# Expert results summed per token by accumulating scatters, and the split of the attention weights moved to ScalarE and VectorE

**Profile.** One profiled execution on the slowest core, in us unless ns is written; L12 is line 12 of the kernel. 1 busy time (PEld: TensorE's weight loads), 2 busy tenths in 40 slices (PEclk: granted clock), 3 DMA queues, 4 the chain that ended last, 5 costly groups with the idle time before them and its releaser, 6 DMA issues. The chain is left out here.

```text
span 2694.3 us, 37926 instructions
## 1 busy us (share of the span) xinstructions
PE 2414.8 (90%) x11818; PEld 1859.6 (69%) x11819; DVE 1609.2 (60%) x1609; ACT 1239.2 (46%) x1771; POOL 467.0 (17%) x475
## 2 busy tenths in 40 slices
PE   5998998999999599999998899579999999999930
PEld 3886575575675487878786688468888888888820
DVE  2567847748657445454543444567577855668839
ACT  3334745736657423232322222136566744657624
POOL 0112002001000252535351110011101111111132
PEclk9999999999999899999999899679999999999975
DMA  7322031040220445555553544168778966779897
GB/s 249 117 98 79 25 105 46 29 115 21 63 75 5 156 152 187 155 181 155 177 165 117 164 151 155 41 238 331 309 284 315 399 257 249 272 280 401 340 359 318
DMA packets 226343, 493.91 MB, mean 183 GB/s; under 512 B 20226, under 2 KB 136962, under 8 KB 200643
## 3 DMA queue, kind: packets, MB, share of 16 engines
q1 hardware_dynamic: 186036, 357.00, 37.1%
q0 software_dynamic: 28832, 103.82, 11.3%
q10 hardware_dynamic: 11376, 31.86, 3.0%
HBM read 408.22 MB, written 84.41 MB: 183 GB/s over the span
## 5 line engine op out<-in xcount | busy, mean ns | idle before, releaser
L1711 DVE TENSOR_TENSOR moe_low<-moe_raw,moe_high 128x2048 fp32r<-128x2048 f32 x192 | 431.2, 2287 | 77.4 <-ACT moe_high L1812 77.4
L1812 ACT CAST moe_high<-moe_raw 128x2048 fp32r<-128x2048 f32 x192 | 357.3, 1910 | 52.6 <-issue 36.8
L905 DVE TENSOR_TENSOR_SCAN att_prod<-att_stay,att_prod,all_causal 128x512 f32<-128x512 f32 x192 | 243.6, 1325 | 37.2 <-ACT att_stay L801 36.8
L1020 PE MATMUL mix_gate_ps<-mix_hT_high,mix_wg_high 128*128 128x512 f32 x512 | 200.9, 392 | 36.0 <-DVE mix_hT_low L1130 24.7
L810 ACT COPY att_prodT<-att_turned 128x512 f32<-128x512 f32 (+3 forms) x320 | 153.8, 530 | 116.6 <-PE att_turned L712 116.3
L1021 PE MATMUL mix_gate_ps<-mix_hT_low,mix_wg_high 128*128 128x512 f32 x512 | 199.9, 390 | 0.0
L1022 PE MATMUL mix_gate_ps<-mix_hT_high,mix_wg_low 128*128 128x512 f32 x512 | 199.8, 390 | 0.0
L1159 DVE TENSOR_TENSOR mix_gate<-mix_gate,mix_branch_ps 128x512 f32<-128x512 f32 x64 | 43.9, 686 | 237.8 <-PE mix_branch_ps L1022 237.8
L712 PE MATMUL att_turned<-all_ident,att_prod 128*128 128x128 f32 x1088 | 159.5, 284 | 10.4 <-DVE att_prod L905 10.1
L712 PEld LDWEIGHTS att_turned<-all_ident,att_prod 128*128 128x128 f32 x1088 | 117.6, 142 | 66.9 <-issue 36.9
L801 ACT ACTIVATE att_stay<-att_z 128x512 f32<-128x512 f32 (+3 forms) x320 | 157.3, 558 | 4.0 <-PE att_z L700 3.9
(11 more groups left out here) (288 smaller groups left out, 5508.4 us busy)
## 6 DMA issues: line engine op xcount, KB each, us to landing
moe_raw<-in_w_exp_gate SPq DMA_DIRECT2D x64, 1024.0 KB, 7.3
moe_raw<-in_w_exp_up SPq DMA_DIRECT2D x64, 1024.0 KB, 8.8
moe_raw<-in_w_exp_down SPq DMA_DIRECT2D x64, 1024.0 KB, 7.7
mix_raw_g<-in_w_in SPq DMA_DIRECT2D x64, 512.0 KB, 4.0
att_x<-hT_rows SPq DMA_DIRECT2D x100, 256.0 KB, 3.2
y_rows<-moe_y ACTq DMA_DIRECT2D x44, 512.0 KB, 8.1
mix_raw_mod<-in_w_ada POOLq DMA_DIRECT2D x32, 512.0 KB, 5.2
y_rows<-moe_zero SPq DMA_DIRECT2D x21, 512.0 KB, 7.1
```

The lines of the kernel that those rows point to most:

```text
L905: dve.tensor_tensor_scan(prod[:, n % PROD_RING, h, 0:m * P], stay[:, n % 2, h, 0:m * P], mask, start, ALU.mult, ALU.max).then_inc(prod_don ...
L1020: pe.matmul(to, w[0][:, k], x[0][:, k], start=(k == 0), stop=False)
L1711: eng.tensor_tensor(low[:, c], raw[:, c], high[:, c].bitcast(F32), ALU.subtract).then_inc(low_done[c], 1)
L1812: act.copy(high[:, c], raw[:, c]).then_inc(high_done[c], 1)
```

**Timings so far.**

| | before |
|---|---|
| median of 3 runs | 2695.21 us |
| profiled execution: its time, its span | 2696.49 us, 2694.3 us |
| busy in the span: TensorE, its weight load | 2414.8 us, 1859.6 us |
| busy in the span: VectorE, ScalarE, GpSimd | 1609.2 us, 1239.2 us, 467.0 us |
| 1770 to 2580 us (experts): TensorE busy, granted clock, DMA share | 797.62 us, 0.99, 0.81 |
| 2594.06 to 2607.37 us: VectorE busy, GpSimd busy | 0.00 us, 9.60 us |
| 2607.37 to 2694.30 us: TensorE busy, VectorE busy, DMA share | 0.00 us, 80.33 us, 0.84 |

**Reference program.**

```python
def hierarchical_moe(h, w_rg, b_rg, w_re, b_re, w_gate, w_up, w_down):
    ...   # top-1 of 4 groups, then top-2 of 8 experts in it
    combine = p_group[:, None] * jax.nn.softmax(top_val, axis=-1)
    expert_id = gsel * EXPERTS_PER_GROUP + top_idx
    ...   # slots sorted by expert; slot_tok, slot_w: token and weight of each
    def expert_block(args):
        xb, e = args
        return (jax.nn.silu(xb @ w_gate[e]) * (xb @ w_up[e])) @ w_down[e]
    ys = lax.map(expert_block, (xs, block_e)).reshape(n_slots, d)
    out = jnp.zeros((n, d), t.dtype).at[slot_tok].add(ys * slot_w[:, None].astype(t.dtype))
    return out.reshape(b, s, d)

x = x + gate1 * hybrid_mixer(modulate(rms_norm(x, norm1_g), shift1, scale1), ...)
x = x + gate2 * hierarchical_moe(modulate(rms_norm(x, norm2_g), shift2, scale2), ...)
return rms_norm(x, norm_f_g)
```

**Modification.** In attention the next pair's weights are loaded into three buffers by SyncE, and ScalarE and VectorE split them at steps 14, 17 and 20 of the 40 of a pass. SyncE also writes zeros into `sum_dram`, a row per token and spare rows. Dispatch writes the 4096 weights to DRAM and makes a table of destination rows. In the expert loop GpSimd gathers each block's weights, VectorE multiplies them into the hidden activations, and GpSimd scatters each result with an accumulating transfer into the token's row, each scatter after the one before it has landed. The load of `x2` for 12 of the 16 final tiles is issued at the end of the expert stage, into the buffer of the raw expert weights. The final stage loads one summed row per token.

```diff
@@ -592,24 +594,6 @@
             return slice(HD * h, HD * (h + 1))
-        @block.gpsimd
-        def _(pool):
-            pool.sem_inc(w_high, 3)
-            pool.sem_inc(w_low, 3)
-            with pool.Fori(1, PAIRS) as g:
-                for j, off in enumerate((0, K_OFF, V_OFF)):
-                    pool.wait_ge(w_low, g * 3 + j)
-                    pool.dma_start(raw[:], w_in[:, :, ds(g * P + off, P)]).then_inc(w_loaded, 16)
-                    pool.wait_ge(w_loaded, g * 48 + (16 * (j + 1) - 48))
-                    pool.wait_ge(piece_used, g * PIECES + RING)
-                    pool.nop(nofuse=True)
-                    pool.tensor_copy(w[0][:, j], raw[:]).then_inc(w_high, 1)
-                    pool.wait_ge(w_high, g * 3 + (j + 1))
-                    pool.tensor_tensor(w[1][:, j], raw[:], w[0][:, j].bitcast(F32), ALU.subtract).then_inc(w_low, 1)
         @block.sync
         def _(sp):
...
+            sp.wait_ge(zero_set, 1)
             with sp.Fori(0, PAIRS - 1) as g:
+                for j, off in enumerate((0, K_OFF, V_OFF)):
+                    if j == 0:
+                        sp.wait_ge(w_low, g * 3 + 3)
+                    sp.dma_start(raw[:, j], w_in[:, :, ds(g * P + (off + P), P)]).then_inc(w_loaded, 16)
+                ZEROS = (TILES + 2) // (PAIRS - 1)
+                for t in range(ZEROS):
+                    sp.dma_start(sum_dram[ds(g * (ZEROS * P) + t * P, P), :], zero[:]).then_inc(zero_stored, 16)
                 store_o(g, 0)
...
+            def split_w(g, j):
+                act.wait_ge(w_loaded, g * 48 + 48)
+                act.copy(w[0][:, j], raw[:, j]).then_inc(w_high, 1)
...
+                    if more and n in W_AT:
+                        split_w(g, W_AT.index(n))
...
+            def split_w(g, j):
+                dve.wait_ge(w_high, g * 3 + (j + 1))
+                low(w[1][:, j], raw[:, j], w[0][:, j]).then_inc(w_low, 1)
...
+                    if more and n - LOW_BEHIND in W_AT:
+                        split_w(g, W_AT.index(n - LOW_BEHIND))
...
-            step(dve.tensor_copy(token[:], const["rows"][:]))
+            step(dve.memset(none[:], 0.0), "none")
+            for j in range(2):
+                step(dve.tensor_scalar(token[:, j], const["rows"][:], 2.0, float(j + 1), ALU.mult, ALU.add))
+            step(dve.tensor_scalar(spare[:], const["rows"][:, 0:1], float(SEQ + 1), None, ALU.add))
...
-                step(dve.tensor_tensor(weight[:, j], gap[:, j], p_group[:, :, 0], ALU.mult))
+                step(dve.tensor_tensor(weight[:, :, j], gap[:, j], p_group[:, :, 0], ALU.mult), "weighted")
...
-            step(dve.tensor_copy(tables["rows"][:], slot_rows[:, 0:BLOCKS + 1]))
+            step(dve.tensor_scalar(code_i[:], slot_rows[:, 0:BLOCKS + 1], -1.0, None, ALU.add))
+            step(dve.tensor_scalar(code_i[:], code_i[:], 1, None, ALU.arith_shift_right))
+            step(dve.tensor_scalar(tables["rows"][:], code_i[:], 0.0, None, ALU.max))
+            step(dve.tensor_copy(tables["code"][:], slot_rows[:, 0:BLOCKS + 1]))
+            step(dve.tensor_scalar(dest_f[:], slot_rows[:, 0:BLOCKS + 1], 0.0, spare[:, 0:1], ALU.is_equal, ALU.mult))
+            step(dve.tensor_tensor(tables["dest"][:], dest_f[:], code_i[:], ALU.add))
+        @block.sync
+        def _(sp):
+            sp.wait_ge(done, at["none"])
+            sp.dma_start(weight_dram[0:1, :], none[0:1, :]).then_inc(weight_stored, 16)
+            sp.wait_ge(done, at["weighted"])
+            sp.dma_start(weight_dram[1:, :].rearrange("(t p j) o -> p t (j o)", p=P, j=2), weight[:],
+                         allow_slow_non_contiguous=True).then_inc(weight_stored, 16)
+            sp.wait_ge(weight_stored, 32)
...
-            all_blocks(sp, work)
-            sp.wait_ge(zero_set, 1)
-            idle = sp.value_load(tables["blocks"][0:1, 1:2], min_val=0, max_val=BLOCKS - 2 * SEQ // P)
-            with sp.Fori(0, idle + 1) as n:
-                sp.dma_start(y_dram[ds((BLOCKS - n) * P, P), :].rearrange("p (r n) -> p r n", n=ZERO_COLS),
-                             zero[:].unsqueeze(1).to_broadcast([P, D // ZERO_COLS, ZERO_COLS])).then_inc(zero_stored, 16)
-            sp.wait_ge(zero_stored, 16 * idle + 16)
+            more = all_blocks(sp, work)
+            o = ordinal(sp, 2 * more + 1)
+            for c in GATE + UP + DOWN:
+                sp.wait_ge(low_done[c], o + 1)
+                sp.dma_start(raw[:, c].rearrange("p (t n) -> p t n", n=D),
+                             x2_dram[2 * c * P:2 * (c + 1) * P, :].rearrange("(t p) n -> p t n", p=P)).then_inc(x2_loaded[c], 16)
...
+            def gather_weight(n, u):
+                pool.wait_ge(act_done, n)
+                pool.tensor_copy(code[u][:], column("code", n)).then_inc(code_set, 1)
+                pool.wait_ge(code_set, n + 1)
+                pool.nop(nofuse=True)
+                pool.indirect_dma_start(weight[u][:], None, weight_dram,
+                                        bass.IndirectOffsetOnAxis(ap=code[u][:], axis=0)).then_inc(weight_loaded[u], 16)
+            def scatter(n, u):
+                pool.tensor_copy(dest[u][:], column("dest", n)).then_inc(dest_set, 1)
+                pool.wait_ge(dest_set, n + 1)
+                pool.wait_ge(y_done, n + 2)
+                pool.nop(nofuse=True)
+                pool.indirect_dma_start(sum_dram, bass.IndirectOffsetOnAxis(ap=dest[u][:], axis=0), y[:, u], None,
+                                        compute_op=ALU.add).then_inc(stored, 16)
+            def scattered(n):
+                pool.wait_ge(stored, 16 * n + 32)
+                pool.sem_inc(y_free, 1)
             def work(n, u, i, first, last):
                 if not last:
                     gather(n + 2, u, i + 1)
+                if not last:
+                    gather_weight(n + 2, u)
+                if not first:
+                    scattered(n - 2)
+                    scatter(n - 1, 1 - u)
+            pool.dma_start(spare[:], weight_dram[0:P, :]).then_inc(stored, 16)
             gather(0, 0, 0)
             gather(1, 1, 0)
+            gather_weight(0, 0)
+            gather_weight(1, 1)
             more = all_blocks(pool, work)
+            scattered(2 * more)
+            scatter(2 * more + 1, 1)
             pool.wait_ge(h_loaded[0], 16 * more + 32)
+            pool.wait_ge(weight_loaded[0], 16 * more + 32)
+            scattered(2 * more + 1)
...
-                act.wait_ge(stored[u], 16 * i + 16)
+                act.wait_ge(y_free, n + 1)
                 act.copy(y[:, u], down[:]).then_inc(y_done, 1)
-                act.wait_ge(y_done, n + 2)
-                act.dma_start(y_dram[ds(n * P, P), :], y[:, u]).then_inc(stored[u], 16)
...
-                dve.tensor_tensor(act_h[:], gated[:], up[:], ALU.mult).then_inc(act_done, 1)
+                dve.wait_ge(weight_loaded[u], 16 * i + 16)
+                dve.scalar_tensor_tensor(act_h[:], gated[:], weight[u][:, 0:1], up[:], ALU.mult, ALU.mult).then_inc(act_done, 1)
...
+        def x(t):
+            return raw[:, t // 2, t % 2 * D:(t % 2 + 1) * D] if t < EARLY else late[:, t - EARLY]
         @block.sync
         def _(sp):
             sp.dma_start(g[:], ins["norm_f_g"].unsqueeze(0).partition_broadcast(P)).then_inc(g_loaded, 16)
             for t in range(TILES):
-                if t >= B:
-                    sp.wait_ge(res_done, t - B + 1)
-                    sp.dma_start(out[0, (t - B) * P:(t - B + 1) * P, :], res[:, t % B]).then_inc(stored[t % B], 16)
-                sp.dma_start(x[:, t % B], x2_dram[t * P:(t + 1) * P, :]).then_inc(x_loaded[t % B], 16)
-            for t in range(TILES - B, TILES):
-                sp.wait_ge(res_done, t + 1)
-                sp.dma_start(out[0, t * P:(t + 1) * P, :], res[:, t % B]).then_inc(stored[t % B], 16)
-            for u in range(B):
-                sp.wait_ge(stored[u], 16 * len(range(u, TILES, B)))
+                sp.dma_start(moe[:, t], sum_dram[t * P:(t + 1) * P, :]).then_inc(sum_loaded[t], 16)
+                if t >= EARLY:
+                    sp.dma_start(late[:, t - EARLY], x2_dram[t * P:(t + 1) * P, :]).then_inc(late_loaded[t - EARLY], 16)
         @block.scalar
         def _(act):
-            def first(t):
-                act.wait_ge(y_loaded[t % B], 32 * (t // B + 1))
-                act.mul(ya[t % B][:], ya[t % B][:], weight[:, 0, t:t + 1]).then_inc(first_done, 1)
-            first(0)
+            def store(t):
+                act.wait_ge(res_done, t + 1)
+                act.dma_start(out[0, t * P:(t + 1) * P, :], moe[:, t]).then_inc(stored, 16)
             for t in range(TILES):
-                if t + 1 < TILES:
-                    first(t + 1)
                 act.wait_ge(x3_done, t + 1)
-                act.activation(junk[:], x[:, t % B], ACT.Square, accum_out=ssq[:, t:t + 1]).then_inc(ssq_done, 1)
+                act.activation(junk[:], x(t), ACT.Square, accum_out=ssq[:, t:t + 1]).then_inc(ssq_done, 1)
                 act.wait_ge(ssq_done, t + 1)
```

(90 more changed lines are left out.)

6 lines of the change are left out of this document (removed).

**Outcome.** New time over old: 0.9881, so faster.

Timed in turn with the kernel before, the changed kernel took 2661.97 us (2660.23 to 2664.51, 4 runs) against 2694.36 us (2693.49 to 2697.41, 4 runs): a ratio of 0.9881, 95% interval 0.9866 to 0.9895, so 32 us less. Its profiled execution has a span of 2661.3 us against 2694.3 us.

A forecast was written before the change was run, and what follows sets the result against it. TensorE was taken to set the pace in the expert stage, VectorE after the last expert block. Sum: 2695.2 - 21 - 7 + 9 + 1.5 + 3 = 2680.7 us; predicted 2681 us, range 2664 to 2708 us.

The forecast's parts named there:

- Final stage, one VectorE pass less over 16 tiles: Final stage: one VectorE pass of 1.28 us per tile goes, 1.3 us with its gap, 21 us less over 16 tiles.
- Start of the final stage, plain loads for gathers: Final stage's wait before VectorE, 13.3 us for two gathers and a ScalarE pass: a plain load needs about 6, 7 less.
- Attention, nine casts and nine subtractions put into a tight loop: Attention: ScalarE casts of about 1.0 us, VectorE subtractions of about 1.3 us, partly taken up by the rings: 3 us more.
- The last scatter: Before the final stage: accumulating scatter waits for its predecessor, takes 12 to 15 us against a 5 us store: 9 us more.
- Dispatch: Dispatch: some eight more short VectorE steps, about 1.5 us more.
- Expert loop unchanged: Expert loop: the serial scatters should fit into the 18 us of a block, so nothing changes there.
- The feared case, scatters longer than a block: Expert loop: scatters outlast a block, ScalarE and TensorE wait; 1 us per block costs 44, 2725 us; slower given 0.19.

**Why the prediction was wrong.**

The forecast was 2681 us, 14 us faster, within 2664 to 2708 us. The kernel took 2662 us, 32 us faster. The main cause of the measured outcome is that the final stage lost one of five VectorE operations per tile, which is worth 22 us; it also starts 8 us sooner after its first transfer. The second cause is that GpSimd's split of the weights no longer stands beside VectorE's scans in attention, which is worth 9 us. The gains of the final stage were forecast, the one in attention was not, and it is the step that failed. Dispatch and the last scatter took back 10 us.

**Final stage, one VectorE pass less over 16 tiles: 21 us forecast, right.** From its first VectorE operation to the end the stage went from 86.9 to 64.5 us. That VectorE alone sets this pace was shown: with one more pass of 1.28 us per tile the changed kernel took 2684.8 us, 22.9 us more.

**Start of the final stage, plain loads for gathers: 7 us forecast, right.** From first transfer to first VectorE operation it went from 13.3 to 5.7 us. The plain load had been put at about 6 us, a figure that no row of the kernel before gave. What the plain loads did and what the earlier load of `x2` did was not tried apart.

**Attention, nine casts and nine subtractions put into a tight loop: 3 us more forecast, 9.1 us less measured. This is the step that failed.** It priced only what ScalarE and VectorE got, and put at nothing, without a reason, what was taken from GpSimd. No engine waited for GpSimd's split in the trace of the kernel before. But GpSimd's casts and subtractions held VectorE's scans back, from 1.26 us to as much as 3.32 us each, at the start of a pass, where TensorE waits for the scans. TensorE's waits for them in attention fell from 10.1 to 1.8 us. The rows give the total, the number and the longest of these waits, before and then after:

```profile
PE att_turned L712 <- DVE att_prod L905: 10.1, 13, 2.1
```

```profile
PE att_turned L706 <- DVE att_prod L915: 1.8, 4, 0.5
```

With the attention part alone put into the kernel before, it took 2684.2 us against 2693.5. With nine such loads, casts and subtractions added to GpSimd again, into buffers that nobody reads, the changed kernel took 2677.0 us, the scans of 3.3 us were back and TensorE's waits for them were 10.6 us; with casts in place of the subtractions it took 2668.5 us and no scan was over 2.1 us.

The Trainium skill says so too, on the page "SBUF — State Buffer": by its section "Who interferes with whom" a VectorE instruction with two inputs in SBUF contends with a GpSimd instruction that reads SBUF, and by its section "Summary: rules for kernel authors" the second to issue is blocked until the first is done. The scans read `att_stay` and a mask, and the trace agrees: a scan that takes 1.26 us alone began at 256.00 us, during a subtraction from 255.08 to 258.24 us, and ended at 259.32 us, 1.08 us after it.

What the work moved to ScalarE and VectorE costs, and where the 9 us arise, is read from the four passes of attention one by one, each of 40 steps and taken here from its first `att_stay` to the end of its last one. The rows are those of the kernel before, of the changed kernel, and of the changed kernel with GpSimd's loads, casts and subtractions added again (stretch, its length, busy us and count of TensorE, its weight load, VectorE, ScalarE and GpSimd, then the granted clock, the DMA share and GB/s):

```profile
240.30:345.90 105.60, 99.45 (x642) 54.20 (x640) 91.25 (x82) 76.11 (x171) 15.62 (x9) 0.99 0.13 36
424.00:529.10 105.10, 101.70 (x645) 56.90 (x642) 89.17 (x82) 76.21 (x170) 10.27 (x6) 0.96 0.10 28
606.50:711.00 104.50, 100.94 (x645) 56.33 (x642) 87.18 (x82) 76.11 (x170) 9.56 (x5) 0.96 0.08 23
784.20:884.10 99.90, 97.98 (x644) 54.23 (x644) 83.09 (x81) 74.29 (x168) 0.00 (x0) 1.00 0.02 6
```

```profile
240.90:340.90 100.00, 97.67 (x642) 53.84 (x640) 86.65 (x85) 78.31 (x174) 0.00 (x0) 1.00 0.18 61
419.20:519.60 100.40, 98.90 (x643) 54.77 (x641) 86.64 (x85) 78.46 (x174) 0.00 (x0) 0.99 0.12 41
598.60:702.40 103.80, 102.34 (x645) 57.52 (x642) 86.65 (x85) 78.77 (x173) 0.00 (x0) 0.95 0.10 37
775.60:875.50 99.90, 97.94 (x644) 54.23 (x644) 83.07 (x81) 74.29 (x168) 0.00 (x0) 1.00 0.02 6
```

```profile
240.50:346.00 105.50, 98.07 (x642) 53.71 (x638) 94.49 (x85) 78.52 (x174) 17.33 (x9) 1.00 0.24 77
424.20:531.50 107.30, 103.82 (x645) 58.05 (x642) 90.38 (x86) 78.84 (x173) 9.39 (x6) 0.94 0.16 53
610.00:716.70 106.70, 103.22 (x646) 57.69 (x643) 89.79 (x85) 78.88 (x173) 8.49 (x5) 0.94 0.14 48
```

The last pass has no split on any engine and takes 99.9 us. In the first pass, where the granted clock is at or near full in all three, the splits on ScalarE and VectorE cost next to nothing: 100.0 us with them alone, and 105.5 us with GpSimd's beside them, where GpSimd's alone make 105.6. From step 12 on, where these splits stand, every pass of the three kernels took 71.1 us, with them or without, to the start of its last `att_stay`. So the 3 us forecast for them were not there, and GpSimd's splits cost some 5.5 us in the first pass.

In the second and third pass the clock has a part. TensorE idles between the projections and the pass, and its granted clock falls: in the changed kernel TensorE was busy for 0.34 of the 2.50 us from 415.0 us on, at a granted clock of 0.53, and from 597.5 to 607.5 us the clock was 0.50, its lower level of 1.2 GHz. So it ran 9 us into the third pass, which took 103.8 us at a mean clock of 0.95. Against the kernel before, the three passes gained 5.6, 4.7 and 0.7 us, 11.0 in all, and the projections between them took 1.8 us longer. With GpSimd's work added again the second and third pass ran at a clock of 0.94, against 0.96 before, and each took 2.2 us longer than before, all of it ahead of step 12. That is most of the difference between the 15 us that the work cost when it was added and the 9 us that its removal gained. Why the clock stays low for longer in one pass than in another is not settled.

**The last scatter: 9 us more forecast, 4.9 us measured; mis-sized.** It took 9.65 us from issue to the next stage, not 12 to 15, and it didn't wait for its predecessor, which had landed before the last result was copied. Without the addition the step took 7.7 us instead of 11.4, so the adding costs 3.7 us, by one trace of each.

**Dispatch: 1.5 us more forecast, 4.7 us measured; mis-sized and in the wrong place.** VectorE's chain, from the first to the last step, grew by only 0.5 us (45.2 to 45.8). But the first gather of rows, that TensorE waits for, took 9.4 us to its first transpose (1756.79 to 1766.17) where it had taken 5.5 us (1765.39 to 1770.92). What is new on GpSimd's queue there is a transfer of 128 four-byte elements ahead of it and two gathers of weights behind it. In five more traces with the new dispatch it took 9.2 to 10.0 us, and 5.2 us with the attention part alone in the kernel before, so it is no chance of one run. Which of the new transfers slows it was not tried.

**Expert loop unchanged: nearly right, 2.6 us less.** 2.3 us of it are the last block, 10.6 us from one result's copy to the next before and 8.3 after. ScalarE used to wait for its copy and issue the store before it cast what the last down product needs (copy at 2576.93, cast at 2578.57 us); with the scatter on GpSimd the cast follows at once (2571.32, 2572.23 us). TensorE waited 3.0 us before that product and 2.0 after, and its first matmuls took 0.63 us each before, at a granted clock of 0.50 (2580.28 to 2583.00 us), and 0.40 after, at 1.00 (2573.78 to 2576.50 us). This is read from the two traces and was not tried alone. The feared case, scatters longer than a block, did not come: 9.9 us to landing in the median and 12.4 at most, against some 18 us of a block.

The terms that missed add up: 12.1 us in attention, 4.1 us in the scatter, 2.6 in the experts, 1.5 between the stages, 1.4 in the final tiles and 0.6 at their start are gains over the forecast, 22.3 us in all; 3.2 us in dispatch and 0.6 ahead of attention are losses. The 18.5 us between them are what the forecast of 14.5 us fell short of the 33.0 us of the traces. The 1.5 us between the stages are within what that part varies by: 824 to 829 us in the traces of kernels that do the same there.

**What to carry to other kernels.**

Work taken off an engine that nobody waits for is not free of effect: list what runs beside the critical engine's two-operand operations, and look at the greatest duration of a group, not only at its median or mean, before it is priced at nothing. GpSimd's elementwise work beside VectorE's cost time at both places tried, where VectorE feeds TensorE; what counted was how long each of GpSimd's instructions lasts, and casts in place of subtractions cost less than half. When work is put back to measure what it costs, compare it pass by pass and with the granted clock beside it, as the sum can hide two effects. A last stage in which one engine works without a gap is the plainest place for a gain: one pass less is worth its duration times the tiles.

**What the runs showed of the hardware.**

- GpSimd's subtraction of 128x1024 elements took 2.35 to 3.16 us, and a VectorE scan or subtraction beside it took up to 2.1 us longer than alone (1.26 to 3.32 us, 1.2 to 3.32 us). Beside GpSimd's casts a scan took at most 0.8 us longer. Of VectorE's 128x512 scans and 128x1024 subtractions that began during such an instruction of GpSimd, 41 of 42 ended 1.07 or 1.08 us after it, whether it was a cast or a subtraction, as if VectorE had been held until GpSimd was nearly done. In the one other case the scan began 0.02 us after the cast and took 1.25 us, and it was the cast that took 2.11 us.
- The same nine loads, casts and subtractions on GpSimd cost 15 us at the start of the passes and 22 us in their middle, where VectorE does its own splits. In the first pass of the changed kernel VectorE was busy for 87% of the first 39.1 us and for 92% of the time from 301.7 to 320.0 us, where the work in the middle fell. TensorE's waits for the scans rose from 1.8 us to 10.6 and 16.3 us, so the lookahead between the engines did not absorb the delays.
- An indirect scatter of 512 KB that adds in float32 took 9.9 us in the median to landing, one that doesn't add 8.1 us, in otherwise the same kernel. GpSimd's own part of it took 1.61 us with the addition and 0.98 us without.
